# Index scores as two stacked fp32r products, with the latent's products between them

**Profile.** One profiled execution on the slowest core, in us unless ns is written; L12 is line 12 of the kernel. 1 busy time (PEld: TensorE's weight loads), 2 busy tenths in 40 slices (PEclk: granted clock), 3 DMA queues, 4 the chain that ended last, 5 costly groups with the idle time before them and its releaser, 6 DMA issues. The chain is left out here.

```text
span 2210.1 us, 32222 instructions
## 1 busy us (share of the span) xinstructions
PE 2095.2 (95%) x10968; PEld 1670.7 (76%) x10968; DVE 1658.3 (75%) x2403; ACT 1410.4 (64%) x1762; POOL 590.3 (27%) x336
## 2 busy tenths in 40 slices
PE   6999989799999999999889999897999999999996
PEld 4779878588888888887376888776888888888862
DVE  2485453699999999998346834546999999999955
ACT  3442752388888888887044337415888888888851
POOL 0010300034444444433011021001444444444320
PEclk9999999899999999999999999998999999999999
DMA  5312213499999999996741140254999999999938
GB/s 199 96 30 61 122 66 146 177 344 380 390 377 367 379 384 388 381 377 237 305 136 59 49 161 2 75 238 151 379 380 381 386 378 376 379 377 376 378 145 358
DMA packets 136062, 572.87 MB, mean 259 GB/s; under 512 B 32356, under 2 KB 58468, under 8 KB 82712
## 3 DMA queue, kind: packets, MB, share of 16 engines
q1 hardware_dynamic: 99096, 504.37, 59.6%
q0 software_dynamic: 36864, 67.19, 8.1%
HBM read 560.41 MB, written 78.14 MB: 289 GB/s over the span
## 5 line engine op out<-in xcount | busy, mean ns | idle before, releaser
L1384 PE MATMUL ps_sum<-w_hi,rowsT_hi 128*128 128x512 f32 x1024 | 426.2, 416 | 15.4 <-DVE rowsT_lo L1494 15.4
L1386 PE MATMUL ps_sum<-w_hi,rowsT_lo 128*128 128x512 f32 x1024 | 406.1, 397 | 0.0
L1324 POOL DMA_INDIRECT rows<-x_rows,index x122 | 290.9, 2385 | 168.6 <-DVE index L1469 161.0
L1482 DVE TENSOR_TENSOR w_lo<-w,w_hi 128x2048 fp32r<-128x2048 f32 x128 | 292.6, 2287 | 46.9 <-ACT w_hi L1534 46.9
L1482 DVE TENSOR_TENSOR w_next_lo<-w_next,w_hi 128x2048 fp32r<-128x2048 f32 x128 | 292.7, 2286 | 20.1 <-ACT w_hi L1534 20.1
L1534 ACT CAST w_hi<-w 128x2048 fp32r<-128x2048 f32 x128 | 245.2, 1917 | 39.0 <-PE ps_sum L1386 18.8
L1534 ACT CAST w_hi<-w_next 128x2048 fp32r<-128x2048 f32 x128 | 245.0, 1914 | 12.4 <-PE ps_sum L1386 7.1
L1384 PEld LDWEIGHTS ps_sum<-w_hi,rowsT_hi 128*128 128x128 f32 x1024 | 195.5, 191 | 51.1 <-issue 17.4
L1386 PEld LDWEIGHTS ps_sum<-w_hi,rowsT_lo 128*128 128x128 f32 x1024 | 193.9, 189 | 44.4
L1409 PE MATMUL ps_sum<-w_hi,hiddenT_hi 128*128 128x512 f32 x512 | 211.3, 413 | 3.9 <-DVE hiddenT_lo L1501 3.9
L1385 PE MATMUL ps_sum<-w_next_lo,rowsT_hi 128*128 128x512 f32 x512 | 202.7, 396 | 0.0
(11 more groups left out here) (256 smaller groups left out, 4667.1 us busy)
## 6 DMA issues: line engine op xcount, KB each, us to landing
w_next<-exp_w SPq DMA_DIRECT2D x192, 1024.0 KB, 8.7
w<-exp_w SPq DMA_DIRECT2D x128, 1024.0 KB, 9.3
w_first<-exp_w SPq DMA_DIRECT2D x32, 1024.0 KB, 6.5
w_last<-exp_w SPq DMA_DIRECT2D x32, 1024.0 KB, 6.6
wbuf<-w_in SPq DMA_DIRECT2D x16, 1024.0 KB, 5.5
got<-y_rows SPq DMA_DIRECT2D x8, 2048.0 KB, 20.8
got<-y_rows SPq DMA_DIRECT2D x16, 1024.0 KB, 24.1
w_out_sb<-w_out SPq DMA_DIRECT2D x2, 4096.0 KB, 19.3
```

Source lines behind the costliest of these rows:

```text
L1324: pool.indirect_dma_start(rows[0:CAP, x.slot, :], None, d["x1_rows"], bass.IndirectOffsetOnAxis(ap=index[0:CAP, x.step, 0:1], axis=0), bou ...
L1384: pe.matmul(ps_up[b][0:CAP], hi, w_hi, start=(k == 0), stop=False)
L1386: mm = pe.matmul(ps_up[b][0:CAP], lo, w_hi, start=False, stop=(k == KD - 1))
L1482: dve.tensor_tensor(w13_lo[x.slot][:, :, k, :], w13[x.slot][:, :, k, :], w13_hi[:, :, k, :].bitcast(F32), ALU.subtract).then_inc(S["up_lo_ ...
```

**Old kernel.**

| | us |
|---|---|
| median of three runs | 2211.39 |
| profiled execution | 2211.91 |
| its span in the trace | 2210.1 |
| TensorE busy | 2095.2 (95%) |
| VectorE busy | 1658.3 (75%) |
| ScalarE busy | 1410.4 (64%) |

**Reference program.**

```python
dq, dk, dv, sq, sk, sv, iq, ik, iw, cq, ckv, kr = split_cols(x @ w_in)
# indexer, for each block of 128 queries: 8 heads of 64, one key of 64
rel = jax.nn.relu(jnp.einsum('bqhe,bse->bqhs', iqb, ik))
score = jnp.einsum('bqh,bqhs->bqs', iwb, rel)
score = jnp.where(causal[None], score, -jnp.inf)
_, idx = lax.top_k(score, n_sel)                 # n_sel = 128
# latent branch
q = (rms_norm(cq, q_norm) @ w_uq).reshape(B, S, 6, 64 + 32)
kv = (rms_norm(ckv, kv_norm) @ w_ukv).reshape(B, S, 6, 64 + 64)
```

**Change tried.** The scores are made of two fp32r products over 128 rows in place of one fp32 product over 64. Of each index query, the upper and the lower part are stacked in 128 partitions; the key, which the projection already gives twice, is held as an upper and a lower part. ScalarE copies the upper parts, VectorE subtracts for the lower ones, into memory that later holds other projections. In the list of units, two scores and two of the latent's units (queries, keys, values) alternate, and the latent's keys and values, which stood behind `dqk`, go along. The lower parts of chunks 9 to 11 stand at other steps of the top-k.

```diff
-    u += [("idx", i, g) for i in (3, 2, 1) for g in range(H_IDX)]
-    u += [("mq", t, c) for t in range(NT) for c in range(2)]
+    scores = [("idx", i, g) for i in (3, 2, 1) for g in range(H_IDX)]
+    latent = [("mq", t, c) for t in range(NT) for c in range(2)]
+    latent += [("kn", h) for h in range(H_MLA)] + [("mv", t) for t in range(NT)]
+    for n in range(0, len(scores), 2):
+        u += scores[n:n + 2] + latent[n:n + 2]
     u += [("dqk", m) for m in range(6)]
-    u += [("kn", h) for h in range(H_MLA)] + [("mv", t) for t in range(NT)]
...
-LOWER_AT = {(3, 8): 7, (2, 0): 8, (2, 10): 9, (1, 6): 10}
+LOWER_AT = {(3, 8): 7, (2, 0): 8, (2, 7): 9, (2, 15): 10, (1, 8): 11}
...
+                        held = units[u - BANKS1]
+                        if held[0] == "ik":
+                            pe.wait_ge(S["ik_low"], 1)
+                        if held[0] == "iq":
+                            pe.wait_ge(S["iq_lo"], held[1] + 1)
...
                         i, g = x[1:]
+                        w = P * (i + 1)
                         if x == ("idx", 3, 0):
-                            pe.wait_ge(S["unit_out"], place[("iq", 3)] + 1)
-                        a = HD * (g % 2)
-                        mm = pe.matmul(out[:, 0:P * (i + 1)], iqT[a:a + HD, g // 2, i * P:(i + 1) * P],
-                                       ikT[a:a + HD, 0:P * (i + 1)], start=True, stop=True)
+                            pe.wait_ge(S["ik_low"], 1)
+                        if i == NT - 1 and g % 2 == 0:
+                            pe.wait_ge(S["iq_lo"], g // 2 + 1)
+                        queries = iq_at[:, g, (i - 1) * P:i * P]
+                        pe.matmul(out[:, 0:w], queries, ik_hi[:, 0:w], start=True, stop=False)
+                        mm = pe.matmul(out[:, 0:w], queries, ik_lo[:, 0:w], start=False, stop=True)
...
                     elif kind == "ik":
-                        o = act.copy(ikT[:, :], src[:, :])
+                        o = act.copy(ik_hi[:, :], src[:, :])
                     elif kind == "iq":
-                        o = act.copy(iqT[:, x[1], :], src[:, :])
+                        act.copy(iq_at[0:HD, 2 * x[1], :], src[0:HD, P:SEQ]).then_inc(S["iq_hi"], 1)
+                        o = act.copy(iq_at[HD:P, 2 * x[1] + 1, :], src[HD:P, P:SEQ])
...
-                for c in range(4, 7):
-                    lower(c)
+                def lower_iq(m):
+
+                    u = place[("iq", m)]
+                    low, high, src = slice(0, HD), slice(HD, P), ps[u % BANKS1]
+                    dve.wait_ge(S["unit_out"], u + 1)
+                    dve.wait_ge(S["iq_hi"], m + 1)
+                    dve.tensor_tensor(iq_at[high, 2 * m, :], src[low, P:SEQ], iq_at[low, 2 * m, :].bitcast(F32), ALU.subtract)
+                    dve.tensor_tensor(iq_at[low, 2 * m + 1, :], src[high, P:SEQ], iq_at[high, 2 * m + 1, :].bitcast(F32),
+                                      ALU.subtract).then_inc(S["iq_lo"], 1)
+
+                dve.wait_ge(S["unit_out"], place[("ik",)] + 1)
+                dve.tensor_tensor(ik_lo[:], ps[place[("ik",)] % BANKS1][:], ik_hi[:].bitcast(F32), ALU.subtract).then_inc(S["ik_low"], 1)
+                lower(4)
+                lower_iq(0)
+                lower_iq(1)
+                lower(5)
+                lower_iq(2)
+                lower_iq(3)
+                lower(6)
...
-                for c in range(11, len(CHUNKS)):
+                for c in range(12, len(CHUNKS)):
                     lower(c)
```

More of the change, by code:

```diff
@@ L314, in _projections @@
     with ExitStack() as ctx:
-        S = _named(ctx, nc, "w_in w_hi w_lo xT_lo small_in unit_made unit_out rel_used "
+        S = _named(ctx, nc, "w_in w_hi w_lo xT_lo small_in unit_made unit_out rel_used iq_hi iq_lo ik_low "
                             "squares mean_squares root latent_ready dve_step q_roped k_roped pool_step kr_zero rest_zero")
@@ L325, in _projections @@
         g_kv = ctx.enter_context(nc.sbuf_tensor("g_kv", [P, 1], F32))
-        ikT = ctx.enter_context(nc.sbuf_tensor("ikT", [P, SEQ], F32))
+        iq_at, ik_hi, ik_lo = sb["iq_stacks"], sb["ik_hi"], sb["ik_lo"]
         rest = ctx.enter_context(nc.sbuf_tensor("rest", [P, NT, IN_WIDTH - REST0], F32))
@@ L330, in _projections @@
         q_tm = ctx.enter_context(nc.sbuf_tensor("q_tm", [P, NT, H_MLA, MQ], F32))
-        iqT = q_tm[:].rearrange("p t h c -> p (t h c)")[:, 0:4 * SEQ].rearrange("p (m s) -> p m s", m=4)
         rot = ctx.enter_context(nc.sbuf_tensor("rot", [P, 2, NT, H_MLA, ROPE // 2], F32))
@@ L485, in _ @@
                     elif kind == "idx":
-                        n = u - place[("idx", 3, 0)]
+                        n = (NT - 1 - x[1]) * H_IDX + x[2]
                         if n >= 2:
@@ L1692, in trunk @@
                         M = lambda name, shape: mixer.enter_context(nc.sbuf_tensor(name, shape, F32))
+                        at = -(-nc.sbuf_base // 32) * 32
+                        early = lambda name, shape, offset: nc.alloc_sbuf_tensor_at(name, shape, F32R, offset=at + offset)
+                        sb |= {"iq_stacks": early("iq_stacks", [P, H_IDX, SEQ - P], 0), "ik_hi": early("ik_hi", [P, SEQ], 6 * SEQ * 4),
+                               "ik_lo": early("ik_lo", [P, SEQ], 7 * SEQ * 4)}
                         sb |= {"dqkT": M("dqkT", [P, 6, SEQ]), "sqkT": M("sqkT", [P, 4, SEQ]),
```

**Predicted.** TensorE was taken to bound the stretch from query projections to the projections' end, with the scores paced by ScalarE and VectorE. A gain of 6.2 us a layer, 12.4 us over two, gave 2199 us; range 2193 to 2206 us.

**Effect.** About level: a run takes 0.35% less time than it did.

The kernel with the change takes 2202.68 us (median of seven runs, 2201.94 to 2204.47), the kernel before 2210.19 us in runs beside it (2208.32 to 2211.49). The ratio is 0.9965, with a 95% interval of 0.9955 to 0.9975: about 7.5 us faster, where 12.4 us were forecast. The forecast range of 2193 to 2206 us holds the time.

The account below looks back on a forecast made before the run.

Parts of the forecast that it names:

- the scores as paced by ScalarE's relu and VectorE's sum: Index scores before the change: the chain behind them, relu and weighted sum, sets their pace; they start 19.7 us before the query products.
- TensorE's wait grow by some 3 us: After two scores, about 0.9 us, TensorE waits for the latent's copy (ckvT) until about 96.8 us, some 3 us longer.
- the dense stretch behind that wait: Scores 7.2 us, query products 7.8 to 10.1, keys and values 8.2: 23 to 25.5 us, ending near 120 to 122.
- the clock as a risk: The gain of 6 to 8 us a layer is less if TensorE's clock stays low; it was 0.50 from 110 to 114 us.
- 6.2 us a layer: The gain taken for each of two layers, from 6 to 8 us a layer; 12.4 us over both.
- the top-k start some 7 us later: The top-k after the scores starts some 7 us later, but TensorE still has projections to do.
- the moved lower parts would be in time: The weight chunks' low parts, moved to other steps of the top-k, were expected in time; no size given.
- The named way to the other side: The longer wait halves the clock for the whole dense stretch: 23 us a layer added against 8 saved; chance of slower 0.05.

**Why the prediction was right in direction and range, and too high in the gain.**

The main cause of the measured gain: some 18 us a layer of TensorE's work on the latent's queries, keys and values (10.1, 5.4 and 2.8 us in the trace before) fills a stretch in which TensorE had been paced by the scores' consumers, and the weight chunks that the later top-k would have delayed get their lower parts sooner. With the order and the places alone, the scores still being fp32, the kernel took 2205.73 us, 4.8 us less than before; with the stacked products too 2202.68 us; with the stacked products alone 2211.47 us, the same as before. With the whole change but the old places of the lower parts it took 2214.45 us, slower than before.

- The forecast took the scores as paced by ScalarE's relu and VectorE's sum, so that a cheaper product saves nothing by itself. Right as far as the time shows: with the stacked products alone it did not change (ratio 1.0004, interval 0.9995 to 1.0013), though the projections were 2.1 and 1.2 us shorter in the one profiled execution. Among other products, where nothing paces the scores, it is worth some 3 us in all, since a group of two scores and two query products takes 2.86 us with it and 3.19 us with fp32 scores.
- The forecast let TensorE's wait grow by some 3 us, until the latent is copied. Right: it went from 2.56 to 5.30 us. The forecast read the earlier wait as standing ahead of the scores; it stood behind the first five of them, which changes nothing in the sum.
- The forecast priced the dense stretch behind that wait at 23 to 25.5 us, ending at 120 to 122 us. This is the step that failed, in size: it took 26.6 us in the first layer, where it ended at 123.27 us, and 25.6 us in the second (1180.86 to 1206.44). The excess is the clock. Behind the 5.30 us wait the granted clock was 0.51 from 97 to 102 us, the half level (1.2 of 2.4 GHz), and the first group of four units took 5.49 us where the next took 2.86 us: 2.6 us lost. In the second layer the first group took 4.46 us, 1.6 us lost. The forecast had named the clock as a risk, but 6.2 us a layer leaves room for less than 2. The stages became 4.0 and 4.8 us shorter, not 6.2.
- The change did not bring this loss so much as move it. Before, the half clock fell on the query products, which took 9.7 us (110.02 to 119.75); at full clock four groups of the change leave 7.8 us for them (an estimate, 4 x (2.86 - 0.92), with 0.92 us for two stacked scores).
- Half a microsecond a layer went into a wait at which the forecast had nothing: TensorE stands 0.5 us for the copy of the transposed queries, ahead of a later projection.
- That the wait and the clock behind it are what the change gave back is shown by one more kernel: with ScalarE copying the latent ahead of the rounding of the next weight chunk, the wait is 0.90 us, the clock stays full, the dense stretch takes 24.1 us (91.55 to 115.60), inside the forecast's 23 to 25.5, and the time is 2189.25 us, 13.4 us less than the change. The Trainium skill, "TensorE: Matmul & The Clock Gate", section "Loop structure matters more than you think", has a long DMA wait between matmuls drop the clock, so that the matmul behind it runs cold; the trace agrees, here behind a wait for ScalarE's copy, with 0.51 behind 5.30 us and 1.00 behind 0.90 us.
- The forecast let the top-k start some 7 us later and cost nothing, since the moved lower parts would be in time. The delay was larger, 11.8 us in the first layer (114.86 before, 126.63 us after), but no wait of TensorE for a lower part shows. It was a nearer thing than the forecast said: with the old places TensorE waits 4.1 us for one chunk in each layer and loses more to the half clock behind that wait, and the kernel takes 11.8 us longer in all.
- The named way to the other side, half clock for the whole dense stretch (2241 us), did not come: the clock was full again from 102 us on.

What stays open is 1 to 2 us: the two stages give 8.8 us in the profiled executions and the medians 7.5 us. Parts that no edit touches differ by more than that between profiled executions: from the second layer's table load to the end they took between 898.5 and 902.8 us.

**What to carry to other kernels.**

Before making an operation cheaper, look at what paces it: here a product that asked less of TensorE was worth nothing until other work of TensorE stood between the scores. Where work is moved forward, look at its inputs too: the copy that released it stood behind a rounding that itself waited for a load, and putting that copy first was worth more than the change. And where a chain on another engine (here the top-k) starts later, all that is interleaved with it is late as well and has to be placed again.

**What the runs showed of the hardware that was not expected.**

- A wait of TensorE can cost more than its length, and equal waits do not cost the same: 5.30 us of waiting in the first layer was followed by about 2.6 us of loss at the half clock, 5.32 us in the second by about 1.6 us. Late in the projections, with the lower parts at their old places, 4.1 us of waiting came with a clock of 0.57 in the window from 182 to 190 us. Behind 0.90 us the clock stayed at 1.00.
- Two fp32 products over 64 rows each, in opposite row halves, run side by side: among other products a pair of 512 columns costs only 0.33 us more than two scores of two fp32r products over 128 rows (groups of 3.19 and 2.86 us), whose four starts, 0.23 us apart, come to 0.92 us.
